# The last column block of the final projection and norm as two halves of 208 columns, with its predecessors' norms placed anew

## The diff under test

Block 0 of the last part is split into two halves of 208 columns, numbered 5 and 6, which are views of the same memory. Each half has its own eight units, its own squares, sum, root, scalings and stores: two stores for half 5, four for half 6. The norms of blocks 4, 5 and 6 are summed by TensorE over all eight slices, without VectorE's fold. The table END says behind which unit each step of these norms is placed; the sum for block 4 now stands behind the third unit of half 5, and block 4's scalings are spread over the units of both halves. The folds, sums and scalings of blocks 1 to 3 stay as they were. Not shown in the diff below are three lines on the host, which keep to the five whole blocks when arrays are packed and unpacked.

```diff
--- before.py
+++ after.py
@@ -19,9 +19,18 @@
 SMP = 128
 C0 = [0, 416, 856, 1296, 1736]
 NS = [416, 440, 440, 440, 440]
+
+HALF_OF = {5: 0, 6: 0}
+C0 += [0, 208]
+NS += [208, 208]
 THIRDS = [(0, 6), (6, 8), (14, 8)]
 ORDER_A = [0, 1, 2, 3, 4]
 ORDER_B = [1, 2, 3, 4, 0]
+ORDER_END = [1, 2, 3, 4, 5, 6]
+
+END = {(5, 2): [("nrm", "fin", 4)], (5, 6): [("scale", 4, 0)], (5, 7): [("scale", 4, 1)],
+       (6, 1): [("nrm", "fin", 5), ("scale", 4, 2)], (6, 3): [("scale", 4, 3)],
+       (6, 4): [("scale", 5, 0)], (6, 5): [("scale", 5, 1)], (6, 7): [("scale", 5, 2), ("scale", 5, 3)]}
 
 
 B_IN = {}
@@ -65,16 +74,14 @@
     for i, s in enumerate(order):
         for o in range(8):
             yield (name, s, o)
-            if o == 1 and i:
-                yield ("fold", nxt, order[i - 1])
-            if nxt == "fin" and i == len(order) - 1:
-
+            if s in HALF_OF:
+                for step in END.get((s, o), ()):
+                    yield step
+            elif i:
                 if o == 1:
+                    yield ("fold", nxt, order[i - 1])
+                if o == 3:
                     yield ("nrm", nxt, order[i - 1])
-                if o in (3, 4, 5, 7):
-                    yield ("scale", order[i - 1], (3, 4, 5, 7).index(o))
-            elif o == 3 and i:
-                yield ("nrm", nxt, order[i - 1])
         yield ("sq", nxt, s)
         if (nxt, s) == (nxt, order[-1]) and nxt != "fin":
             yield ("fold", nxt, s)
@@ -105,12 +112,12 @@
                 for o in range(8):
                     yield ("fo", ti, s, o)
         else:
-            for step in out_steps("fo2", nxt, order):
+            for step in out_steps("fo2", nxt, order if f == 1 else ORDER_END):
                 yield step
         if f == 1 and ti < 2:
             yield ("xk",) if ti == 0 else ("xv",)
     if f == 2:
-        yield ("nrm", "fin", order[-1])
+        yield ("nrm", "fin", ORDER_END[-1])
 
 
 def mix_steps():
@@ -310,7 +317,10 @@
 
     ps = [es.enter_context(nc.psum_tensor(f"ps{i}", [128, 512], F32)) for i in range(8)]
 
-    xs = [xT[:, 8 * c0:8 * (c0 + n)].rearrange("p (k t) -> p k t", k=8) for c0, n in zip(C0, NS)]
+    xs, ys = [[ap[:, 8 * c0:8 * (c0 + n)].rearrange("p (k t) -> p k t", k=8) for c0, n in zip(C0[:5], NS)] for ap in (xT, y_d)]
+    for half, whole in HALF_OF.items():
+        for views in (xs, ys):
+            views.append(views[whole][:, :, C0[half]:C0[half] + NS[half]])
     U = Uf[:, :].rearrange("p (k t) -> p k t", k=8)
     U32 = Uf.bitcast(F32)[:, :].rearrange("p (k t) -> p k t", k=8)
     sq = sqf[:, :].rearrange("p (k t) -> p k t", k=8)
@@ -428,7 +438,7 @@
             ins.then_inc(*group.mark(("nrm",) + key))
 
         def norm_sum(stage, s):
-            if stage == "f1" or (stage, s) == ("fin", ORDER_B[-1]):
+            if stage == "f1" or (stage == "fin" and s in ORDER_END[-3:]):
                 ones_sum((stage, s), NS[s])
             else:
                 folded_sum((stage, s), NS[s])
@@ -451,7 +461,7 @@
 
         def out_unit(f, ti, s, o):
             kh = THIRDS[ti][1]
-            pe.wait_ge(dve_out, ("u", f, ti, kh - 1, s))
+            pe.wait_ge(dve_out, ("u", f, ti, kh - 1, HALF_OF.get(s, s)))
             unit(("fo", f, ti, s, o), dve_out, B_OUT[f, ti, o // 4], (o % 4) * 128, U, s, n_k=kh)
 
         def memory_keys():
@@ -845,7 +855,7 @@
             c0, n = C0[s], NS[s]
             dve.wait_ge(group, key)
             if ti:
-                dve.wait_ge(dve_out, ("fo", f, ti - 1, s, o))
+                dve.wait_ge(dve_out, ("fo", f, ti - 1, HALF_OF.get(s, s), o))
             else:
                 dve.wait_ge(h_made, (f"f{f}", s, 3))
             v.scalar_tensor_tensor(out=xs[s][:, o, :], in0=bank(key)[:, 0:n], scalar=0.5, in1=xs[s][:, o, :],
@@ -861,7 +871,8 @@
 
         def ffn(f):
             for step in ffn_steps(f):
-                if step == ("nrm", "fin", ORDER_B[-2]):
+                if step in (("nrm", "fin", 4), ("nrm", "fin", 5)):
+
                     continue
                 if step[0] == "nrm":
                     norm_apply(*step[1:])
@@ -1168,12 +1179,15 @@
         s.dma_start(out=np_p.rearrange("p (g r) -> p g r", g=4), in_=ahist).then_inc(*st_st.mark("ahist"))
         sp.wait_ge(act_copy, ("us", 4, 3))
         s.dma_start(out=nc_p.rearrange("p (g r) -> p g r", g=4), in_=uhist).then_inc(*st_st.mark("last"))
-        for i in ORDER_B:
-            parts = 4 if i == ORDER_B[-1] else 2
+        for i in ORDER_END:
+            parts = 4 if i == ORDER_END[-1] else 2
             for part in range(parts):
                 k0, k1 = 8 * part // parts, 8 * (part + 1) // parts
-                i_, _, o_ = x_part(i, k0, k1)
                 sp.wait_ge(h_made, ("fin", i, k1 // 2 - 1))
+                if i in HALF_OF:
+                    i_, o_ = xs[i][:, k0:k1, :], ys[i][:, k0:k1, :]
+                else:
+                    i_, _, o_ = x_part(i, k0, k1)
                 s.dma_start(out=o_, in_=i_).then_inc(*y_st.mark((i, part)))
 
         s.wait_ge(kv_st.sem, kv_st.n)
...
```

More of the change, by code:

```diff
@@ L1268, in make_in_maps @@
         m["x"] = f(np.concatenate([x[c0:c0 + n].T.reshape(8, 128, n).transpose(1, 0, 2).reshape(128, 8 * n)
-                                   for c0, n in zip(C0, NS)], axis=1))
+                                   for c0, n in zip(C0[:5], NS)], axis=1))
         m["mem"] = f(f(inp["mem_prompt"][c]).T.reshape(8, 128, 256).transpose(1, 0, 2).reshape(128, 2048))
@@ L1290 @@
     R = res.results
-    y = [np.concatenate([_rows(R[c]["y"][:, 8 * c0:8 * (c0 + n)], n) for c0, n in zip(C0, NS)]) for c in range(NCORES)]
+    y = [np.concatenate([_rows(R[c]["y"][:, 8 * c0:8 * (c0 + n)], n) for c0, n in zip(C0[:5], NS)]) for c in range(NCORES)]
     y_prompt = np.stack([a[SMP:] for a in y]).astype(np.float32)
```

## The program it belongs to

```python
def _rms(x, g):
    xf = x.astype(jnp.float32)
    y = xf * lax.rsqrt(jnp.mean(xf * xf, axis=-1, keepdims=True) + EPS)
    return (y * g.astype(jnp.float32)).astype(x.dtype)

def _swiglu_half(x, g, w_in, w_out):
    h = _rms(x, g)
    gate, up = jnp.split(h @ w_in, 2, axis=-1)
    return x + 0.5 * ((jax.nn.silu(gate) * up) @ w_out)

def _layer(x, ...):
    x = _swiglu_half(x, g_ffn1, w_ffn1_in, w_ffn1_out)
    z = _rms(x, g_mix) @ w_mix_in
    ...                                   # pooling and short convolution of z: p, c
    x = x + concat(p, c) @ w_mix_out
    x = _cross_attn(x, g_xq, w_xq, w_xo, mem_k, mem_v)
    x = _swiglu_half(x, g_ffn2, w_ffn2_in, w_ffn2_out)
    return x, new_pool, new_conv

y_prompt = _rms(yp, g_final)              # final norm, prompt and sample tokens alike
y_sample = _rms(ys, g_final)
```

## Where the time went without the edit

| what | value |
| --- | --- |
| time, median of 3 | 1404.14 us (1403.99 to 1405.45) |
| time of the profiled execution | 1405.19 us |
| its span on the slowest core (7) | 1403.7 us; the cores 1398.0 to 1403.7 |
| TensorE matmuls, busy | 1361.1 us, 97% |
| VectorE, busy | 597.5 us, 43% |
| ScalarE, busy | 375.9 us, 27% |
| stores of y | 8 of 880 KB, landing in 3.6 us; 4 of 416 KB, in 2.5 us |
| chain that ended last | TensorE 86%, DMA 5%, VectorE 4%, ScalarE 2% |

### Profiler output for the unedited kernel

The page is one execution under the profiler, slowest core; times in us unless marked ns, Lnnn a source line. Parts: engine busy times, 40 slices in busy tenths (PEclk is TensorE's granted clock), DMA queues, the critical chain, the costliest instruction groups (busy, mean ns, idle before and its releaser), DMA issues.

```text
span 1403.7 us, 21378 instructions; the slowest of 8 cores (1398.0 to 1403.7 us)
## 1 busy us (share of the span) xinstructions
PE 1361.1 (97%) x7834; PEld 725.6 (52%) x7834; DVE 597.5 (43%) x1078; ACT 375.9 (27%) x719; POOL 44.4 (3%) x86
## 2 busy tenths in 40 slices
PE   4999999999999999999999999999999999999996
PEld 1455555555555555555555555555555555555553
DVE  2523522234222278876772257722432224322276
ACT  4631021100111134444334555411011110011132
POOL 0000000000000000000001111000000000000000
PEclk9999999999999999999999999999999999999998
DMA  9822172210811303003715788311131120311023
GB/s 230 172 43 41 18 134 45 47 31 1 150 31 34 57 17 61 17 1 60 123 31 93 128 148 139 58 24 30 31 61 30 31 55 6 61 30 31 1 104 152
DMA packets 21716, 89.75 MB, mean 64 GB/s; under 512 B 3824, under 2 KB 7024, under 8 KB 15728
## 3 DMA queue, kind: packets, MB, share of 16 engines
q0 software_dynamic: 13600, 66.20, 28.2%
q1 hardware_dynamic: 7440, 22.12, 4.6%
q10 hardware_dynamic: 576, 0.07, 0.0%
HBM read 142.97 MB, written 11.60 MB: 110 GB/s over the span
## 4 chain that ended last, share of the span: by engine, by line
PE 86%; DMA 5%; DVE 4%; ACT 2%; issue 2%; DVEq 0%; SPq 0%; POOL 0%; ACTq 0%; POOLq 0%
PE ps L447 82%; DMA Z<-cv 2%; DMA wsl<-wts 2%; DVE hT L819 1%; DVE xT L819 1%; ACT sq L631 1%; DVE xT L851 1%; DMA xT<-x 1%; PE ps L551 1%; PE ps L540 1%; PE ps L427 0%; PE ps L476 0%; PE ps L582 0%; PE ps L532 0%; ACT rstd L648 0%
## 5 line engine op out<-in xcount | busy, mean ns | idle before, releaser
L447 PE MATMUL ps<-hT,wsl 128*128 128x440 bf16 (+1 forms) x4800 | 896.5, 348 | 4.8 <-DVE hT L819 4.3
L447 PEld LDWEIGHTS ps<-hT,wsl 128*128 128x128 bf16 x4800 | 468.7, 98 | 419.2 <-issue 12.2
L447 PE MATMUL ps<-U,wsl 128*128 128x440 bf16 (+1 forms) x2080 | 387.3, 348 | 0.0
L902 DVE TENSOR_TENSOR U<-ps,sg 128x440 bf16<-128x440 f32 (+1 forms) x220 | 133.9, 611 | 477.2 <-PE ps L447 476.6
L447 PEld LDWEIGHTS ps<-U,wsl 128*128 128x128 bf16 x2080 | 204.0, 98 | 180.0 <-issue 2.0
L678 ACT ACTIVATE sg<-ps 128x440 f32<-128x440 f32 (+1 forms) x220 | 117.2, 534 | 599.3 <-PE ps L447 595.7
L851 DVE SCALAR_TENSOR_TENSOR xT<-ps,xT 128x440 f32<-128x440 f32 (+1 forms) x240 | 143.8, 610 | 130.4 <-PE ps L447 129.3
L819 DVE SCALAR_TENSOR_TENSOR hT<-xT,gains_sb,rstd 128x440 bf16<-128x440 f32 (+1 forms) x160 | 95.2, 666 | 59.8 <-ACT rstd L648 59.8
L631 ACT ACTIVATE sq<-xT 128x880 bf16<-128x880 f32 (+1 forms) x100 | 89.3, 922 | 106.1 <-DVE xT L851 59.1
L1090 POOL DMA_DIRECT2D wsl<-wts x47 | 24.9, 530 | 1083.6 <-PE ps L447 903.0
L859 DVE TENSOR_TENSOR xT<-ps,xT 128x440 f32<-128x440 f32 (+1 forms) x80 | 46.0, 605 | 14.5 <-PE ps L447 14.1
(11 more groups left out here) (68 smaller groups left out, 346.5 us busy)
## 6 DMA issues: line engine op xcount, KB each, us to landing
wsl<-wts POOLq DMA_DIRECT2D x43, 1024.0 KB, 10.0
Z<-ck POOLq DMA_DIRECT2D x16, 512.0 KB, 7.1
Z<-cv POOLq DMA_DIRECT2D x16, 512.0 KB, 9.7
xT<-x SPq DMA_DIRECT2D x16, 440.0 KB, 12.0
y<-xT SPq DMA_DIRECT2D x8, 880.0 KB, 3.6
wsl<-wts POOLq DMA_DIRECT2D x4, 768.0 KB, 9.7
xT<-x SPq DMA_DIRECT2D x4, 416.0 KB, 6.8
y<-xT SPq DMA_DIRECT2D x4, 416.0 KB, 2.5
```

The lines of the kernel that those rows point to most:

```text
L447: ins = t.matmul(b[:, 0:n], lhsT=wsl[blk % 4][:, k * 512 + col:k * 512 + col + 128], rhs=rhs[:, k, C0[s]:C0[s] + n], start=(k == 0), stop= ...
L902: v.tensor_tensor(out=U[:, jl, c0:c0 + n], in0=bank(key)[:, 0:n], in1=sg[sgs.index.get(key, 0)][:, 0:n], op=ALU.mult).then_inc(*dve_out.ma ...
```

## Expected

At the run's end TensorE's wait and a serial tail bound the kernel, then VectorE after the change. Last scaling 3.0 us sooner, less some 0.5 us of store queueing, nets 2.5 to 3 us: 1401.2 us, range 1399.6 to 1403.2.

## Measured

Run time stayed within half a per cent, down by 0.22%.

The changed kernel took 1401.83 us (median of 18 runs) against 1404.88 us for the kernel before, run beside it. The ratio is 0.9978, with a 95% interval of 0.9971 to 0.9984: about 3.1 us, or 0.22%, faster.

The account below looks back on a forecast made before the run.

Parts of the forecast that it names:

- The wait: Before block 4's sum: TensorE's 2.62 us idle almost goes, and the sum ends near 1380.4, 2 us sooner.
- The clock: In the 48 matmuls behind block 4's fold matmuls, 10.29 us before at a fallen granted clock: expected to stay up.
- VectorE as the next limit: Ahead of the last add: VectorE's small adds and scalings end it near 1393.0 instead of 1393.2; TensorE ends near 1390.7.
- The tail: Behind the last add: squares, sum and roots shrink by about 1.1 us; eight scalings take 2.9 instead of 4.6 us.
- The stores: At the kernel's end: rows become 832 bytes, and the last six stores queue by some 0.5 us.
- The slower end that the prediction allowed for: Last half's four 208 KB stores drain serially, nearly 2 us each, to near 1404; time 1407 us; over 0.2% slower: 0.07.
- the attribution: Gain placed behind the last add, in the shorter tail; last scaling at 1397.9 instead of 1400.9, 3.0 us less.

## Afterwards

### Why the time was right and the reason half wrong

The main cause of the measured 3.1 us is that TensorE hardly waits any more, and so no longer loses its clock. Before the change it stood idle 2.62 us in front of block 4's channel sum, until VectorE had folded the squares, and then ran the next stretch at a mean granted clock of 0.63. Three runs show that this wait is the cause. Without the fold, with the last block left whole, the kernel took 1401.5 us (0.9980 of the time before). With the fold kept and the sum merely placed two units later, it took 1401.71 us (0.9981). With the halves kept and the fold and the wait put back, it took 1404.47 us (0.9999).

- **The wait was priced rightly.** The prediction said that the sum for block 4 would end 2 us sooner with hardly any idle time and that the clock would stay up. The trace after shows 1.85 us sooner, 0.34 us idle and a granted clock of 1.00.
- **The clock was read from a stretch and not from the average.** The 48 matmuls behind the wait took 10.29 us before; 48 of the same shape took 8.60 us in the kernel without the fold, so the clock cost 1.69 us. In the trace before, the weight loads, one of which stands ahead of each matmul, start 347 ns apart from 1383.39 to 1386.51 us, which is 416 columns at 1.2 GHz. They begin 1.5 us after TensorE resumed work (1381.84). An idle time of 0.71 us in front of block 2's sum, earlier in the same trace, left the clock at 1.00 (1355 to 1361 us). The Trainium skill ("TensorE: Matmul & The Clock Gate", section "Part 1: The HAM clock gate (the "warmup" mystery)") gives the clock a half rate and a full rate, set by how busy the engine has been recently; the trace agrees, with 347 ns in the one and 174 ns (416 columns at 2.4 GHz; 5.57 us for the 32 weight loads from 1386.51 us on) in the other.

```profile
1383.39 0.15 PEld L447 LDWEIGHTS ps<-U,wsl 128*128 128x128 bf16 x1 [0.20 <-issue]
1383.73 0.15 PEld L447 LDWEIGHTS ps<-U,wsl 128*128 128x128 bf16 x1 [0.20 <-issue]
1384.08 0.15 PEld L447 LDWEIGHTS ps<-U,wsl 128*128 128x128 bf16 x1 [0.20 <-issue]
```

- **VectorE as the next limit was right.** The prediction had TensorE's last unit end early and VectorE's small adds and scalings hold up the last add, 0.2 us earlier than before; it came 0.72 us earlier. Moving two pairs of the first half's scalings behind the last add brought that add 1.27 us forward, to 0.49 us behind TensorE's last unit, which shows the limit.
- **The tail was sized rightly.** Squares, sum and roots of the last half were to be 1.1 us shorter; the time from the last add to the first of the last scalings fell from 3.07 to 2.20 us, 0.87. Eight scalings were to take 2.9 instead of 4.6 us; they took 2.85 instead of 4.59.
- **The stores took back less.** The narrow stores were to cost some 0.5 us. From the last scaling to the span's end the trace shows 3.02 us instead of 2.84, 0.18 us more. The slower end that the prediction allowed for, with the last four stores draining one behind the other at nearly 2 us each, did not come: they landed in 2.5 us in the median, and the span ended at 1400.0 us, not near 1404. So the gain came out a little above the 2.5 to 3 us of the forecast; that the time still lies 0.6 us above the forecast one is the kernel before, at 1404.88 us beside the change and at 1404.14 us in the runs that the forecast started from.
- **The step that failed is the attribution.** The prediction put the gain behind the last add, in the halved tail. As a sum of differences this holds (2.61 of 3.33 us to the last scaling), but a difference at a place is not a cause there. The halves shorten the tail by 2.61 us and bring the last add later by as much: with an unfolded sum in both, counted from the start of block 3's sum, the last step common to all of these kernels, the last add ends at 22.56 us with halves and at 19.93 us with the block whole, 2.63 later, and the last scaling ends at 27.61 and 27.59. Of the 2.63 us, 1.58 are TensorE's, whose last unit ends at 20.80 instead of 19.22 (0.92 of them go to the first half's own channel sum, which stands between the units); 1.05 are VectorE's, whose last add ends 1.76 instead of 0.71 us behind that unit. The times agree: without the fold 0.9978 of the time before with halves and 0.9980 with the block whole, and with the fold and its wait 0.9999 with halves. The halving is worth nothing that these runs resolve; it sits on the path twice with opposite signs. The prediction added up the path of the finished change and never asked what each of its two parts would give alone.

What stays open: how much of the 3 us is the wait and how much the clock was not separated by a run; the trace gives 2.62 and 1.69 us, of which the unfolded sum hands back 1.12 us in longer sums (1.65 instead of 0.53 us). The trace of the kernel with the later sum ends 0.6 us sooner than that of the change (30.00 against 30.63 us from block 3's sum), but the times don't resolve it. The halves together with the later folded sum were not tried.

### What to carry to other kernels

When an engine waits in order for a helper's result, first move the waiting step behind work that is ready: one step placed two units later gave 1401.71 us, as much as a change that split a block, dropped a fold and rearranged three norms (1401.83 us). A short wait of TensorE has to be priced with the stretch behind it: 2.62 us idle cost another 1.69 us at the lower clock. Where a change has two parts, price each alone and both together: here the unfolded sum alone gave the whole gain, and the halves, with the fold and its wait kept, gave none (0.9999).

### What the runs showed of the hardware

The queue of stores can become the end of the kernel. With the scalings of the last 16 slices done back to back, the last scaling ended 0.79 us sooner but the span only 0.14 us: the six stores with 832-byte rows (two of 416 KB, four of 208 KB) ran one behind the other, at 320 to 370 GB/s in nearly every slice of the DMA view. Halving a store's bytes did not shorten its landing: 416 KB before and 208 KB after both took 2.5 us from issue to landing; but the rows became narrower with it (832 bytes instead of 3,328), so that the runs do not say what fewer bytes alone would do. The Trainium skill ("DMA: Bandwidth & Descriptors", section "Anatomy of one DMA — SWDGE (gpsimd) path") puts a fixed cost of about 2.0 us on a DMA, measured there on GpSimd's path. These stores are SyncE's, and no run here separates a fixed part; of those that landed at the end the quickest took 2.4 us before the change and 2.4 after, which agrees with a floor of that size.
